# Loads of V cut into 512 KB pieces and a first gate-table turn one chunk later, in the expert stage of a decoder layer

### Which function is being tuned?

```python
u = peer_u[eidx]
v = peer_v[eidx]
act = jax.nn.gelu(jnp.einsum('td,tpkd->tpk', xb, u).astype(jnp.float32), approximate=False)
return jnp.einsum('tpk,tpkd->td', (gate * act).astype(v.dtype), v)
```

### Which lines change?

Three things. V of group 0 is loaded in four pieces of 512 KB after chunks 87, 92, 97 and 102 rather than in one load of 2 MB after chunk 108. V of group 1 is loaded in four pieces after chunks 119 to 122 rather than at once behind the gates and gelus after chunk 118. And the exponentials and the turn (transpose) of the first 128 rows' chosen experts come at chunks 30 and 31 rather than 29 and 30; the quads then start at chunk 33 and are spread over 81 chunks, not from 32 over 82, and the gathered rows of that stretch follow.

```diff
-    E_AT, R_AT = (29, 57, 84), (30, 58, 85)
-    SL_AT, W_AT, GP_AT, G3_AT, V_AT = 118, 121, 105, 119, 108
+    E_AT, R_AT = (30, 57, 84), (31, 58, 85)
+    SL_AT, W_AT, GP_AT, G3_AT = 118, 121, 105, 119
+    V0_AT, V1_AT = (87, 92, 97, 102), (119, 120, 121, 122)
-    quad_at = [32 + q * 82 // NQD for q in range(NQD)]
+    quad_at = [33 + q * 81 // NQD for q in range(NQD)]
-    row_due = ([0] * PRE + [30 + i * 25 / (HALF3 - PRE) for i in range(HALF3 - PRE)]
+    row_due = ([0] * PRE + [31 + i * 24 / (HALF3 - PRE) for i in range(HALF3 - PRE)]
...
+            def load_v_piece(g, c):
+                sp.dma_start(v_raw[g][:, c, :], v_v[:, g * GJ + c, :]).then_inc(v_in[g], 16)
...
-                if n == V_AT:
-                    sp.wait_ge(topk_done, 1)
-                    load_v(0)
+                if n in V0_AT:
+                    if n == V0_AT[0]:
+                        sp.wait_ge(topk_done, 1)
+                    load_v_piece(0, V0_AT.index(n))
...
                     load_gates(0)
                     load_gelus(0)
-                    load_v(1)
+                if n in V1_AT:
+                    load_v_piece(1, V1_AT.index(n))
...
-                act.wait_ge(v_in[g % 2], 16 * (g // 2 + 1))
+                act.wait_ge(v_in[g % 2], 16 * (GJ + g // 2))
```

### What does the profiler show before the change?

How to read it: one execution, slowest core, us unless ns; L and a number is a source line. 1 busy time by engine, 2 the same in 40 slices (tenths; PEclk the granted TensorE clock), 3 DMA queues, 4 the chain that set the end, 5 groups by cost and what they waited for, 6 DMA issues and landing times.

```text
span 2242.8 us, 34152 instructions
## 1 busy us (share of the span) xinstructions
PE 2130.6 (95%) x13278; PEld 1878.7 (84%) x13278; DVE 1478.1 (66%) x3063; ACT 994.3 (44%) x1763; POOL 908.8 (41%) x608
## 2 busy tenths in 40 slices
PE   8999999987998998999999989999899999999998
PEld 7798988765555986999989989999897887888886
DVE  3334232346777455397999779776536989888886
ACT  2122322233777331333346666766544455444552
POOL 1000222312110001346877648677664655555530
PEclk9999999997999999999999999999999999999999
DMA  6234333346110533326888989999989999999992
GB/s 211 77 135 112 109 108 112 112 157 172 46 40 19 192 115 117 106 84 230 292 269 296 300 292 335 305 359 369 345 293 367 375 380 383 390 386 397 385 359 116
DMA packets 190376, 518.56 MB, mean 231 GB/s; under 512 B 15700, under 2 KB 85448, under 8 KB 185480
## 3 DMA queue, kind: packets, MB, share of 16 engines
q1 hardware_dynamic: 138792, 330.80, 42.0%
q0 software_dynamic: 50848, 184.53, 22.2%
q10 hardware_dynamic: 576, 1.05, 0.1%
HBM read 446.70 MB, written 73.75 MB: 232 GB/s over the span
## 4 chain that ended last, share of the span: by engine, by line
PE 49%; DMA 5%; DVE 4%; ACT 1%; issue 1%; SPq 0%; POOL 0%; DVEq 0%; ACTq 0%
PE ps_e L2475 22%; PE ps_e L2446 6%; PE ps_e L2447 6%; PE ps_e L2450 6%; DMA u_raw<-in_peer_uT 4%; PE ps_e L2467 3%; PE ps_e L2499 1%; PE ps_e L2505 1%; PE ps_e L2510 1%; PE ps_e L2506 1%; PE ps_e L2435 1%; DMA e_gate<-gate_tables 1%; DVE row L2806 1%; ACT one_b L2560 0%; DMA v_raw<-in_peer_v 0%
## 5 line engine op out<-in xcount | busy, mean ns | idle before, releaser
L2446 PE MATMUL ps_e<-hTh,u_hi 128*128 128x384 f32 x1024 | 358.2, 350 | 3.7 <-ACT gelu_out L2553 3.7
L2395 POOL TENSOR_TENSOR u_lo<-u_raw,u_hi 128x1024 fp32r<-128x1024 f32 x128 | 316.3, 2472 | 109.4 <-ACT u_hi L2547 108.2
L2388 POOL DMA_INDIRECT row<-in_peer_v,sparse_idx x160 | 269.5, 1684 | 224.1 <-DVE y L2814 164.8
L2447 PE MATMUL ps_e<-hTl,u_hi 128*128 128x384 f32 x1024 | 350.3, 342 | 0.0
L2475 PE MATMUL ps_e<-v_hi,w_hi 128*128 128x512 f32 x768 | 244.0, 399 | 5.3 <-DVE v_lo L2834 5.3
L2475 PE MATMUL ps_e<-v_lo,w_hi 128*128 128x512 f32 x768 | 241.6, 396 | 0.0
L2475 PE MATMUL ps_e<-v_hi,w_lo 128*128 128x512 f32 x768 | 241.5, 396 | 0.0
L2834 DVE TENSOR_TENSOR v_lo<-v_raw,v_hi 128x1024 fp32r<-128x1024 f32 x128 | 161.7, 1265 | 104.7 <-ACT v_hi L2586 104.7
L2806 DVE CUSTOM_DVE_ANT_0 row<-row,ps_e 128x1024 f32<-128x1024 f32 x150 | 179.1, 1213 | 35.5 <-DMA row<-in_peer_u,sparse_idx 31.5
L2450 PE MATMUL ps_e<-hTh,u_lo 128*128 128x384 f32 x1024 | 200.8, 338 | 0.5 <-POOL u_lo L2395 0.5
L2446 PEld LDWEIGHTS ps_e<-hTh,u_hi 128*128 128x128 f32 x1024 | 196.6, 192 | 4.0 <-ACT u_hi L2547 4.0
(11 more groups left out here) (535 smaller groups left out, 4576.4 us busy)
## 6 DMA issues: line engine op xcount, KB each, us to landing
u_raw<-in_peer_uT SPq DMA_DIRECT2D x128, 512.0 KB, 5.4
v_raw<-in_peer_v SPq DMA_DIRECT2D x32, 2048.0 KB, 10.6
hidden_gelu<-gelu_out SPq DMA_DIRECT2D x64, 384.0 KB, 6.1
gate_tables<-g_buf SPq DMA_DIRECT2D x48, 512.0 KB, 8.6
e_gate<-gate_tables SPq DMA_DIRECT2D x32, 768.0 KB, 12.9
gelu_in<-hidden_gelu SPq DMA_DIRECT2D x32, 768.0 KB, 15.6
w_raw<-in_w_tiles SPq DMA_DIRECT2D x45, 512.0 KB, 3.6
gw_raw<-in_merge_tiles SPq DMA_DIRECT2D x16, 512.0 KB, 3.8
```

The source lines that it names most:

```text
L2388: pool.indirect_dma_start(out=row[:, :], out_offset=None, in_=io.peer_u if i < U_END else io.peer_v, in_offset=bass.IndirectOffsetOnAxis(a ...
L2395: pool.tensor_tensor(u_lo[:, n % UB, :, :], u_raw[:, n % UB, :, :], u_hi[:, n % UB, :, :].bitcast(F32), ALU.subtract).then_inc(ul_done, 1)
L2446: pe.matmul(ps[:, n % 2, 0:TD], u_hi[:, n % UB, dc, :], hTh[:, dc, :], start=(dc == 0), stop=False)
L2447: pe.matmul(ps[:, n % 2, 0:TD], u_hi[:, n % UB, dc, :], hTl[:, dc, :], start=False, stop=False)
```

### How long did it take before?

| what | value |
|---|---|
| median of 3 runs | 2250.08 us (2248.5 to 2254.09) |
| the profiled execution's own time | 2244.5 us |
| its span | 2242.8 us |
| PE busy | 2130.6 us, 95% |
| DVE busy | 1478.1 us, 66% |
| ACT busy | 994.3 us, 44% |
| granted clock, mean | 0.982 |
| HBM traffic over the span | 232 GB/s |

### What happened to the run time?

Faster: a run takes 0.54% less time than it did.

Timed side by side on one chip, nine runs each, the kernel went from a median of 2250.08 us (2247.24 to 2262.32) to 2238.58 us (2230.93 to 2244.84): ratio 0.9946, 95% interval 0.9927 to 0.9965, about 12 us. Timed again later beside other variants it was 0.9948 (0.9926 to 0.9971).

The account below looks back on a forecast made before the run. PE was taken as the limit, losing time in a few gaps. Gains of about 4 us (V of group 0), 5 (V of group 1) and 3 (first turn) sum to 12, taken as 10: 2240 us, range 2233 to 2250.

Parts of the forecast that it names:

- V of group 0: Behind group 0's 2 MB load: about 9 us of stall and low clock, less what early pieces cost; net gain about 4 us.
- V of group 1: Behind gates, gelus and V issued together: the next u block comes over 6 us sooner with pieces; gain about 5 us.
- the smallest term: First turn: PE idles 5.2 us and loses 1.9 to the clock; half counted as gain, 3 us.
- a remainder of 1.5: At group 0's old load place: the gate pieces sent there alone would still leave about 1.5 us.
- 3 to 4 us come back: Early stretch, DMA share 0.99: a piece takes 1.5 us, three of four fall among gate pieces, costing 3 to 4 us.
- The 2 us held back: Sum of 12 us taken as 10, since part may reappear as waits in the V groups.
- The rival: Early V pieces make gate bursts stall PE and drop the clock, three times 4 us; about 2257 us; slower given 0.07.
- its other half: At the second turn: VectorE, one chunk shorter, stalls it; part of the about 2257 us case, no separate size.

### Why was the prediction right in its sum and wrong in its terms?

The forecast was 2240 us and the kernel took 2238.58 us. The direction and the size were right; the split was not, and the errors cancelled, which is luck.

**The main cause is the turn, and it was the smallest term.** TensorE transposes (turns) the chosen experts of 128 rows at a time; from them VectorE makes the one-hot tiles for the gate-table matmuls, four rows each (the quads). The first turn with its exponentials, and the quads, one chunk later were given 3 us, half of a 7 us loss at the first turn. Alone they measured 0.9974 (0.9957 to 0.9991) of the time before, about 6 us of the 12; with them put back, the two V parts together measured 0.9992 (0.9973 to 1.0012), no gain to be seen, where the whole has 0.9946. At the first turn 3 us was about right: from chunk 28 to chunk 57 TensorE took 164.6 us on average in four traces with the old turn and 160.9 in five with the new one, 1 us of which is a quad that now comes later. The step that failed is that the sum stopped there. What it missed is the second turn, at chunk 58. Before, the first quad of the second 128 rows stood at chunk 59, and VectorE stood 4.9 us waiting for the turned experts with ranking work behind it. With the quads later that quad is at chunk 60 and VectorE doesn't wait. From chunk 57 to chunk 64 TensorE took 40.8 to 42.3 us in the four traces with the quads as they were and 37.6 in all six with them later: 3 to 5 us that no term held. The quads alone one chunk later gave the same 37.6 there but no gain (1.0010, 0.9990 to 1.0030), since in that trace TensorE lost 22.5 us (idle time plus the cost of the lower clock) from 1150 to 1300 us, behind the first turn, against 7.6 to 16.0 in the other nine.

**V of group 0 (four pieces after chunks 87 to 102, not one load after chunk 108): 4 us forecast, none of its own shown.** The removal was sized about right: 9 us less a remainder of 1.5 were forecast, and chunks 108 to 118 took 57.0 us on average in five traces with the one load and 50.2 in five with the pieces. The step that failed is "3 to 4 us come back": chunks 86 to 108 took 123.7 us on average with the one load and 129.4 with the pieces, and with these pieces as the only change the loss from 1460 to 1600 us rose from 3.6 to 13.3 us, 10.5 of it idle. A piece among gate pieces costs more than its own 1.5 us: a u block behind it is late (13.88 us in the changed kernel, at most 10.49 on the chain of waits in that stretch before), ScalarE waits for it (4.8 us in the changed kernel), and TensorE, once it goes on, runs at the lower clock for a while (2.8 us lost in that stretch with these pieces alone). The time with these pieces alone was 1.0006 (0.9989 to 1.0023), which excludes 4 us.

**V of group 1 (four pieces after chunks 119 to 122, not at once after chunk 118): 5 us forecast.** The mechanism held in every trace: with these pieces there is no wait behind chunk 118, where there were 1.5 to 3.7 us without. The size was read from one trace, and that trace was the dearest: chunks 118 to 127 took 39.9 to 43.5 us in five traces without the pieces, 43.5 in that of before, and 38.0 in all five with them, so about 4 us on average. Alone they measured 1.0001 (0.9986 to 1.0015), which leaves 3 us at most; why it isn't the 4 is not shown. Beside the moved turn they seem to give more (0.9953 for turn and pieces, 0.9974 for the turn alone), but those intervals overlap.

**The 2 us held back** for new waits in the V groups were not needed: from the last chunk on TensorE took 547.2 us before and 545.7 after.

**The rival** of the forecast, early pieces that stall TensorE long enough to drop the clock, is what V of group 0 did, though its place gave back as much; its other half, a dearer second turn from one chunk less, was the wrong way round.

**What stays open:** whether the V parts give more once the turn has moved. Both V parts alone (0.9992) and the turn alone (0.9974) multiply to 0.9966, at the edge of the whole's interval (0.9927 to 0.9965, and 0.9926 to 0.9971 when timed again), and that product has an error of its own. Beside the moved turn the V parts make the step from 0.9974 to 0.9946, about 6 us; counted by chunks over all traces they are worth about 5, which the interval of both alone (no gain to 6 us) also holds. So such an interplay is neither needed nor excluded. From 1460 to 1600 us the kernel with both V parts and the old turn lost 14.8 us and the whole 9.3 to 10.0, but the turn with V of group 0 lost 15.0 in a trace of 2253.49 us, 11 us above its own median; so this differs from execution to execution.

### What carries over to other kernels?

When a schedule is shifted, work out for every later event which two things now fall into the same step: here an even spacing put a consumer right behind its producer at the second and the third turn, and at the second TensorE paid for it. Moving it, together with the first turn, gave about 6 us alone; the two large transfers that looked like the problem gave nothing to be seen alone. Moving a large transfer into a stretch with a DMA share of 0.99 moved most of the stall with it here (7 us gained, 6 lost); compare the loss of both stretches before counting a gain. And when single executions of one kernel differ by more than the effect (2241 to 2263 us here), size a term from several traces or a timing of that part alone, not from one gap.

### What did the runs show of the hardware that was not expected?

A VectorE operation of 0.2 us can take 2.9. In the kernel after, VectorE (start, us):

```profile
1139.72 0.23 DVE L2742 TENSOR_TENSOR partf<-partf,shift 128x64 f32<-128x64 f32 x1
1139.98 2.87 DVE L2743 TENSOR_SCALAR partf<-partf 128x64 f32<-128x64 f32 x1
```

and GpSimd:

```profile
1139.43 0.94 POOL L2394 DMA_INDIRECT row<-in_peer_u,sparse_idx  x1 [0.30 <-issue]
1140.39 2.40 POOL L2401 TENSOR_TENSOR u_lo<-u_raw,u_hi 128x1024 fp32r<-128x1024 f32 x1
```

The 64-element operation ends at 1142.85 us, 0.06 us after GpSimd's subtraction (1142.79); its neighbours of the same size take 0.2 us. In this trace all eleven of these short operations that took over 1.5 us end 0.04 to 0.08 us after a subtraction of GpSimd's. Such holds fall on the resolving steps of VectorE that stand between TensorE and its one-hot tiles: with the quads alone moved, two of them (2.95 and 3.04 us) made up 6 of the 15 us of resolving behind the first turn. The Trainium skill, page "SBUF — State Buffer", section "SBUF: two separate sides", says that, for certain kinds of VectorE operations, VectorE and GpSimd share a pair of ports as an exclusive lock, that whichever starts first has it for its whole instruction, and that "the other fully blocks". The trace agrees: VectorE's record begins 0.41 us before the subtraction's, but GpSimd was already issuing a row gather then (from 1139.43 us), with the subtraction right behind it.
